# First tiles of a one-core encoder block: norm weights spread by TensorE, turnings placed inside the products

**Profiler page.** One profiled execution on the slowest core, in us unless ns is written; L12 is line 12 of the kernel. 1 busy time (PEld: TensorE's weight loads), 2 busy tenths in 40 slices (PEclk: granted clock), 3 DMA queues, 4 the chain that ended last, 5 costly groups with the idle time before them and its releaser, 6 DMA issues.

```text
span 1377.6 us, 18722 instructions
## 1 busy us (share of the span) xinstructions
PE 1361.4 (99%) x6644; PEld 1136.2 (82%) x6644; DVE 879.1 (64%) x1220; ACT 670.1 (49%) x1347; POOL 883.3 (64%) x624
## 2 busy tenths in 40 slices
PE   8999999999999999999999999999999999999998
PEld 7998888767987888888888888888888888888886
DVE  5799998787987798664278732233332333484878
ACT  6432243677686774354386433333333333544454
POOL 1598256335678986502355787777777773799653
PEclk9999999999999999999999999999999999999999
DMA  5676133333028554301535232333333225933454
GB/s 206 206 246 217 54 91 91 110 112 104 1 64 303 182 184 154 100 23 39 192 113 193 94 102 96 107 100 115 115 100 108 99 85 188 368 95 98 120 202 153
DMA packets 137756, 183.56 MB, mean 133 GB/s; under 512 B 10304, under 2 KB 82368, under 8 KB 137664
## 3 DMA queue, kind: packets, MB, share of 16 engines
q1 hardware_dynamic: 135360, 177.25, 39.0%
q10 hardware_dynamic: 2304, 5.13, 1.0%
HBM read 136.98 MB, written 45.35 MB: 132 GB/s over the span
## 4 chain that ended last, share of the span: by engine, by line
PE 88%; DVE 3%; ACT 3%; POOL 2%; DMA 2%; issue 1%; DVEq 0%; SPq 0%; ACTq 0%; POOLq 0%
PE ps L1441 26%; PE ps L1443 26%; PE ps L1442 26%; PE ps L1432 4%; PE ps L1948 2%; PE ps L1648 2%; PE ps L1615 2%; PE ps L1700 1%; DVE x L3830 1%; DMA raw<-o_sums 1%; DVE yf L3823 1%; POOL w_lo L1311 0%; POOL w_lo L1246 0%; POOL z L1265 0%; DMA raw<-in_w_in_dram 0%
## 5 line engine op out<-in xcount | busy, mean ns | idle before, releaser
L1441 PE MATMUL ps<-w_hi,t_hi 128*128 128x512 f32 (+2 forms) x576 | 219.4, 381 | 2.9 <-DVE y L3368 1.4
L1442 PE MATMUL ps<-w_lo,t_hi 128*128 128x512 f32 (+2 forms) x576 | 217.5, 378 | 0.0
L1443 PE MATMUL ps<-w_hi,t_lo 128*128 128x512 f32 (+2 forms) x576 | 217.5, 378 | 0.0
L1173 POOL TENSOR_TENSOR w_lo<-raw,w_hi 128x512 fp32r<-128x512 f32 (+1 forms) x52 | 82.7, 1597 | 95.7 <-ACT w_hi L2212 95.6
L1441 PEld LDWEIGHTS ps<-w_hi,t_hi 128*128 128x128 f32 x576 | 108.2, 188 | 21.8 <-issue 2.5
L1443 PEld LDWEIGHTS ps<-w_hi,t_lo 128*128 128x128 f32 x576 | 108.2, 188 | 17.7
L1442 PEld LDWEIGHTS ps<-w_lo,t_hi 128*128 128x128 f32 x576 | 108.2, 188 | 17.0
L1327 POOL TENSOR_TENSOR w_lo<-raw,w_hi 128x512 fp32r<-128x512 f32 x32 | 42.0, 1320 | 97.4 <-ACT w_hi L2688 97.4
L3732 DVE TENSOR_TENSOR ev<-ps,ev 128x512 f32<-128x512 f32 x21 | 14.5, 691 | 134.6 <-PE ps L1443 134.6
L2878 ACT ACTIVATE ev<-ps 128x512 f32<-128x512 f32 x63 | 37.4, 594 | 86.4 <-PE ps L1443 86.4
L2822 ACT ACTIVATE ws<-tables 128x512 fp32r<-128x512 f32 x42 | 26.4, 632 | 107.6 <-POOL tables L1349 107.6
(11 more groups left out here) (391 smaller groups left out, 4133.6 us busy)
## 6 DMA issues: line engine op xcount, KB each, us to landing
raw_a<-in_ffn_w_gu_dram SPq DMA_DIRECT2D x44, 256.0 KB, 3.1
raw_b<-in_ffn_w_gu_dram SPq DMA_DIRECT2D x44, 256.0 KB, 3.1
f_rows<-fs SPq DMA_DIRECT2D x44, 256.0 KB, 3.7
gain_b<-f_rows SPq DMA_DIRECT2D x39, 256.0 KB, 2.7
tables<-f_rows SPq DMA_DIRECT2D x38, 256.0 KB, 2.6
f_rows<-fa SPq DMA_DIRECT2D x33, 256.0 KB, 3.4
raw<-in_xa_wo_dram SPq DMA_DIRECT2D x32, 256.0 KB, 2.6
wd_rest<-in_ffn_w_down_dram SPq DMA_DIRECT2D x15, 512.0 KB, 6.6
```

The source lines that it names most:

```text
L1173: nc.gpsimd.tensor_tensor(w_lo[:, k, 0:width], raw[:, k, 0:width], w_hi[:, k, 0:width].bitcast(F32), ALU.subtract).then_inc(w_split, 1)
L1441: nc.tensor.matmul(out, a_hi, b_hi, start=start, stop=False, skip_group_check=onto)
L1442: nc.tensor.matmul(out, a_hi, b_lo, start=False, stop=False, skip_group_check=onto)
L1443: return nc.tensor.matmul(out, a_lo, b_hi, start=False, stop=stop, skip_group_check=onto)
```

**Timings so far.**

| | us |
|---|---|
| median of 3 runs | 1380.32 (1380.2 to 1381.08) |
| the profiled execution's own time | 1379.43 |
| its span in the profile | 1377.6 |
| TensorE (PE) busy | 1361.4 (99%) |
| VectorE (DVE) busy | 879.1 (64%) |
| GpSimd (POOL) busy | 883.3 (64%) |
| ScalarE (ACT) busy | 670.1 (49%) |

**Reference program.**

```python
def rms_norm(x, w):
    xf = x.astype(jnp.float32)
    y = xf * lax.rsqrt(jnp.mean(xf * xf, axis=-1, keepdims=True) + EPS)
    return (y * w.astype(jnp.float32)).astype(x.dtype)

# reference(), first lines (later: window attention, retention, cross-attention, SwiGLU)
    h = rms_norm(x, norm_mix_pre[l])
    z = h @ w_in[l]
```

**Patch.**

1. The norm weights come as one row of 1024 instead of a transfer that spreads them over 128 partitions. TensorE spreads the row by two matmuls with a row of ones into PSUM banks 2 and 3. VectorE reads them there for tiles 0 to 2, then copies them to `gain_a`, which tiles 3 to 7 use.
2. TensorE turns the first half of tile t+1 after six of the eight weight blocks of tile t, and the second half after the product. Both halves of tile 7 are turned at the first of these places. A product starts when the first half's low parts are there, and waits for the second half's before its fifth weight block (tile 7 waits for both at its start).
3. ScalarE and VectorE have other orders: the row sums of tile t+1 stand between the two halves of tile t; the norm of tile t+1 stands between the low parts of the two halves.
4. Tiles 0 to 2 are scaled by halves; 8 instead of 12 turnings of the identity come first.

```diff
-WARM_UP = 12
+WARM_UP = 8
+X_BY_HALVES = 3
+        ones_row = z[0:1, NT - 1, 2 * D:2 * D + P]
-            sp.dma_start(gain_a[:, :], rows(norm_mix_pre)).then_inc(ga_in, 16)
 # TensorE
+            def turn_x(t, *halves):
+                for half in halves:
+                    if half == 0 and t < X_BY_HALVES:
+                        pe.wait_ge(x_half, t + 1)
+                    else:
+                        pe.wait_ge(scaled, t + 1)
+                    if t >= 2:
+                        pe.wait_ge(dve_ev, 2 * (t - 2) + half + 1)
+                    for j in range(4 * half, 4 * half + 4):
+                        last = transpose_to(4 + 2 * (t % 2) + half, j % 4 * P, z[:, t, j * P:(j + 1) * P])
+                    last.then_inc(turned, 1)
             def first_piece(t):
-                pe.wait_ge(dve_ev, 2 * t + (2 if t else 1))
+                order = range(NK) if t < NT - 1 else [*range(RING, NK), *range(RING)]
+                pe.wait_ge(dve_ev, 2 * t + (1 if t < NT - 1 else 2))
...
                 for n, k in enumerate(order):
+                    if k == RING and t < NT - 1:
+                        pe.wait_ge(dve_ev, 2 * t + 2)
...
+                    if n == NK - 3 and t + 1 < NT:
+                        turn_x(t + 1, *((0,) if t + 1 < NT - 1 else (0, 1)))
+                if t + 1 < NT - 1:
+                    turn_x(t + 1, 1)
+            pe.wait_ge(set_up, 4)
+            pe.wait_ge(ga_in, 16)
+            for half in range(2):
+                nc.tensor.matmul(ps[:, 2 + half, :], ones_row[:, :], gain_a[0:1, half * 512:(half + 1) * 512],
+                                 start=True, stop=True).then_inc(set_up, 1)
+            pe.wait_ge(ident_in, 16)
             for i in range(WARM_UP):
-                transpose_to(3, i % 4 * P, ident[:, :])
-            turn_x(0)
-            first_piece(0)
-            turn_x(1)
-            for t in range(1, NT):
-                if t + 1 < NT:
-                    turn_x(t + 1)
+                transpose_to(1, i % 4 * P, ident[:, :])
+            turn_x(0, 0, 1)
+            for t in range(NT):
                 first_piece(t)
 # ScalarE
+            act.dma_start(gain_a[0:1, :], norm_mix_pre[0:1, :]).then_inc(ga_in, 16)
             act.dma_start(ident[:, :], identity).then_inc(ident_in, 16)
...
             hi_parts(TURNED["x"], t_hi, 0)
-            for k in range(RING, NK):
-                first_round(k)
+            first_round(4)
+            first_round(5)
             row_sums(1)
-            for t in range(2, NT):
-                row_sums(t)
-                hi_parts(TURNED["x"] + 2 * (t - 1), t_hi, (t - 1) * P)
-                first_out(t - 2)
-            hi_parts(TURNED["x"] + 2 * (NT - 1), t_hi, (NT - 1) * P)
+            first_round(6)
+            first_round(7)
+            for t in range(1, NT):
+                hi_parts(TURNED["x"] + 2 * t, t_hi, t * P, (0,))
+                if t + 1 < NT:
+                    row_sums(t + 1)
+                hi_parts(TURNED["x"] + 2 * t, t_hi, t * P, (1,))
+                if t + 1 < NT:
+                    first_out(t - 1)
 # VectorE
+            dve.wait_ge(set_up, 6)
+            invert(0)
+            x_normed_half(0, 0)
+            x_normed_half(0, 1)
+            x_lows(0, 0)
+            first_low(1)
+            x_lows(0, 1)
+            first_low(3)
+            first_low(5)
+            invert(1)
+            x_normed_half(1, 0)
+            first_low(7)
+            x_normed_half(1, 1)
+            x_lows(1, 0)
+            invert(2)
+            x_normed_half(2, 0)
+            x_lows(1, 1)
+            x_normed_half(2, 1)
+            for half in range(2):
+                nc.vector.tensor_copy(gain_a[:, half * 512:(half + 1) * 512], bank(2 + half)).then_inc(set_up, 1)
+            dve.wait_ge(set_up, 8)
+            for t in range(2, NT):
+                x_lows(t, 0)
+                if t + 1 < NT:
+                    x_normed(t + 1)
+                x_lows(t, 1)
```

More of the change, by code:

```diff
@@ L543, in build @@
         kv_in, KV_IN = (c_in, rope_in), (64, 16)
-        x_half, HALF_IN = half_in, 1
+        x_half, HALF_IN = half_in, X_BY_HALVES
         win_v = w_in[0].rearrange("(k p) m -> k p m", p=P)
@@ L1494, in turn_rows @@
                     last.then_inc(turned, 1)
[L1497 to L1502, removed]
+            def turn_x(t, *halves):
[9 more added lines that the diff above has]
+                    last.then_inc(turned, 1)
             def first_piece(t):
-                pe.wait_ge(dve_ev, 2 * t + (2 if t else 1))
+                order = range(NK) if t < NT - 1 else [*range(RING, NK), *range(RING)]
+                pe.wait_ge(dve_ev, 2 * t + (1 if t < NT - 1 else 2))
                 if t >= 4:
                     pe.wait_ge(z0_out, t - 3)
-                order = range(NK) if t < NT - 1 else [*range(RING, NK), *range(RING)]
                 for n, k in enumerate(order):
+                    if k == RING and t < NT - 1:
+                        pe.wait_ge(dve_ev, 2 * t + 2)
                     if t == 0:
-                        if k == RING:
-                            pe.wait_ge(dve_ev, 2)
                         if k % 2:
@@ L2162, in square_root, with hi_parts @@
                                      scale=1.0 / n).then_inc(rooted, 1)
-            def hi_parts(n, dst, col):
-                for half in range(2):
+            def hi_parts(n, dst, col, halves=(0, 1)):
+                for half in halves:
                     act.wait_ge(turned, n + half + 1)
@@ L3045, in invert, with lo_parts @@
                 dve.wait_ge(inverted, inversions)
-            def lo_parts(hi_count, n, hi, lo, col):
-                for half in range(2):
+            def lo_parts(hi_count, n, hi, lo, col, halves=(0, 1)):
+                for half in halves:
                     dve.wait_ge(act_ev, hi_count + half + 1)
@@ L3058, in _ @@
             nc.vector.memset(one[:, :], 1.0).then_inc(set_up, 1)
+            nc.vector.memset(ones_row, 1.0).then_inc(set_up, 1)
             def first_low(k):
@@ L3065, in first_low @@
                 nc.vector.tensor_tensor(lo, first_raw(k), hi.bitcast(F32), ALU.subtract).then_inc(first_odd, 1)
-            dve.wait_ge(ga_in, 16)
-            for t in range(NT):
-                invert(t)
[L3070 to L3082, removed]
@@ L3083, in _, with x_lows, x_normed_half @@
-            lo_parts(ACT_EV["x"] + 2 * (NT - 1), TURNED["x"] + 2 * (NT - 1), t_hi, t_lo, (NT - 1) * P)
+            def x_lows(t, half):
+                lo_parts(ACT_EV["x"] + 2 * t, TURNED["x"] + 2 * t, t_hi, t_lo, t * P, (half,))
+            def x_normed_half(t, half):
+                c = slice(half * 512, (half + 1) * 512)
+                nc.vector.scalar_tensor_tensor(out=z[:, t, c], in0=z[:, t, c], scalar=rstd[:, t:t + 1], in1=bank(2 + half),
+                                               op0=ALU.mult, op1=ALU.mult).then_inc((x_half, scaled)[half], 1)
@@ new lines, in x_normed @@
+            def x_normed(t):
+                invert(t)
+                nc.vector.scalar_tensor_tensor(out=z[:, t, 0:D], in0=z[:, t, 0:D], scalar=rstd[:, t:t + 1],
+                                               in1=gain_a[:, :], op0=ALU.mult, op1=ALU.mult).then_inc(scaled, 1)
+            dve.wait_ge(set_up, 6)
[6 more added lines that the diff above has]
+            first_low(3)
```

**Forecast.** TensorE was taken to bound the kernel; 5.5 us lost less 1.7 us gained made 3.8 us lost, taken a little lower because hops between engines are estimated: 1383.9 us, range 1381.6 to 1385.4.

**Outcome.**

| | before | after |
|---|---|---|
| median | 1380.38 us (1380.2 to 1381.08, 6 runs) | 1387.95 us (1387.15 to 1393.55, 6 runs) |
| span of the profiled execution | 1377.6 us | 1386.3 us |
| first matmul of the second stage (416 columns) starts at | 49.17 us | 57.15 us |

What follows compares the result with a forecast made beforehand.

Steps and rivals of the forecast that it cites:

- the direction: Whole kernel: slower by over 0.2% had chance 0.66, within 0.2% 0.28, faster by over 0.2% 0.06.
- a loss of 5.5 us: First stage: TensorE standing still, about 4.9 us in tiles 2 to 6 plus some 0.6 us at tile 7.
- the gain: Head and first products: 0.6 us earlier start plus 2.24 us of waits, less 1.1 us, gives 1.7 us won.
- The main cause: From tile 2 on: a 4.14 us chain to the second low parts against 3.31 us of TensorE work.
- tiles 2 to 6: TensorE stands still 0.8 to 1.1 us in each of these tiles, about 4.9 us lost.
- weight blocks that are rounded later: ScalarE puts tile 1's row sums ahead of rounding the last two weight blocks, costing about 1.1 us.
- The winning back: First two products and turnings: placing turnings inside products recovers 2.24 us of lost time, except about 1.1 us.
- The start: First product: without the transfer spreading the norm weights, it starts 0.6 us earlier than 10.23 us.
- tile 7: Turned whole only two weight blocks before its own product, it adds some 0.6 us of loss.
- the stage's loss reaches the end undiminished: After the first tiles TensorE stays busy, so whatever the first stage gains or loses should reach the kernel's end in full.

**Why the prediction had the direction right and the size wrong.**

The forecast was 1383.9 us, 3.5 us slower, as a loss of 5.5 us less a gain of 1.7 us. Measured were 1387.95 us, 7.6 us slower. By the trace the loss is larger than forecast by 1 us, and in place of the gain stands a further loss of 1.4 us. (A "turning" is the transposing of a tile by TensorE, "low parts" are what rounding leaves; a product needs the turned tile and its low parts.)

**The main cause, 5.6 us of the trace's 8.0, was foreseen.** From tile 2 on, the second half's low parts stand behind the next tile's norm, and that behind row sums that start only after the first half's copy. In the trace this is a chain of 4.16 us without TensorE in every tile, and the step from tile to tile (from one turning to the next) is 5.83 instead of 4.71 us. I had summed the chain to 4.14 us and forecast 4.9 us for tiles 2 to 6; five steps of 1.12 us more are 5.6 us. Moving the next tile's row sums and norm out of the way, in a kernel whose norm weights came by the transfer as before, took the median from 1386.86 to 1382.9 us and the step to 5.00 us: 4 us belong to the order itself.

**The step that failed is the gain.** I had put it together from a first product that starts 0.6 us earlier, and 2.24 us of waits in the first products won back, less 1.1 us for weight blocks that are rounded later. The winning back held, 1.3 us net against 1.1; the start and the pace, of which I took no account, turned the gain of 1.7 us into a loss of 1.4 us.

*The start.* The first product started 0.6 us later, not earlier (10.83 against 10.23 us). I had looked at the transfer that went away, and not at what TensorE now does in its place: two one-row matmuls take it from 2.92, when the row has landed, to about 6.6 us, the turnings of the identity come behind them, and the turning of tile 0 starts at 8.35 us, where it had started at 7.57. The first half of tile 0's norm was ready near 7.5 us before and near 7.6 us now, so what came last for that turning was TensorE itself. The size is partly luck: in the profile of the same head with the later tiles' norm moved, the row landed 0.64 us earlier (2.28 us), and the first product started at 10.19 us, level with before. None of the three profiles with the spread shows a start 0.6 us earlier.

*The pace.* Up to 15.69 us the matmuls of the first product came every 0.29 us instead of 0.16 us, 1.2 GHz by the column count. With 12 instead of 8 turnings of the identity and all else as in the changed kernel, the product started at the same time, ran at 0.16 us, and the stage ended 2.1 us earlier, although that kernel's time did not fall (1389.29 us). In the kernel before with nothing but 8 instead of 12 turnings, half of the product ran at 0.29 us as well; so the spread is not needed for it. Whether the number of turnings decides is open: in the profiles with 8 the first record of the clock stood at 15.88, 14.30 and 13.63 us, all inside the product; with 12 at 8.16, 8.85, 8.98 and 9.30 us, ahead of it, but once at 13.80 us. The 8.85 and the 13.80 come from two kernels in which TensorE does the same ahead of the product, so chance has a part. The Trainium skill ("TensorE: Matmul & The Clock Gate", Part 1: The HAM clock gate) says that the moment varies from run to run of the same kernel; no kernel was profiled twice here, but that pair fits. The Trainium skill (the same page, Part 4: PE-mode transpose) says that the full clock does not engage for turnings; here it did, as in four profiles nothing but turnings or one-row matmuls stood ahead of the rise.

**Placing the turnings inside the products came at a price of its own.** With the spread undone and the norm moved back, only the turnings inside the products and the order of the first tiles were left of the change, and that kernel took 1382.9 us, ratio to before 1.0022 (1.0013 to 1.0032): a loss. Its step is 5.00 against 4.71 us. Turning a tile only a quarter of a product ahead makes each product's first matmul meet a low part just made: 0.43 us instead of 0.16. Turned whole at the same place the step is 5.02 us, so it is the distance and not the halving. Before, tiles were turned a whole product ahead, and the low parts were done some 0.8 us before their product (31.18 against 31.97 us in one tile).

**Sum.** The trace of the changed kernel gives each term, counted from the starts of matmuls and turnings, with 3.84 us for a product and 0.87 us for a turning as TensorE's own work:

| us lost (minus: won) | forecast | measured |
|---|---|---|
| start of the first product | -0.6 | 0.6 |
| half pace of the first product | not in the sum | 2.1 |
| other waits up to the first turning of tile 2, less those before | -1.1 | -1.3 |
| tiles 2 to 6 | 4.9 | 5.6 |
| tile 7 | 0.6 | 0.9 |
| sum | 3.8 | 7.9 |

From 10.83 to 21.39 us TensorE has 7.6 us of work and took 10.6, so 3.0 us are lost, 2.1 of them to the pace; the kernel before lost 2.1 us in its whole stage. (The 2.24 us of the forecast mix a start from the timeline with one from the chain; on the timeline alone it is 2.1.) From 50.56 to 57.15 us it has 5.7 us of work and took 6.6.

**The way to the end.** That the stage's loss reaches the end undiminished held only in part, and that 7.98 us at the end of the stage and 7.6 us in the medians come so close is partly luck. Up to 360 us the matmuls of the changed kernel stay 7.7 us late; near 510 us another 1.1 us is lost, and this profile ends 8.7 us behind (1386.3 less 1377.6). In the six kernels tried behind it, the median is 0.6 to 3 us further from the kernel before than the loss at the end of the stage says. What is added far behind the change differs from profile to profile.

**What to carry to other kernels.**

Before moving work "inside" the bottleneck engine's stream, count the chain through the other engines from that work to its first use, and compare it with the work left in between: here 4.16 us of chain against some 3.3 us of matmuls, in every tile. In an engine that works in written order, work for the next round that stands ahead of work that this round waits for is part of that chain: moving it behind gave back 0.83 us a tile. And where a transfer is replaced by work of an engine, place that work in the engine's own order first: here the turning of tile 0 stood behind the one-row matmuls and the turnings of the identity.

**What the hardware showed beyond that.**

**A collision worth 1.7 us.** Between 359 and 368 us, far behind the change, VectorE and GpSimd start an operation within 0.04 to 0.34 us of each other. VectorE's and GpSimd's rows of the changed kernel:

```profile
367.19 0.75 DVE L3423 SCALAR_TENSOR_TENSOR z<-z,rstd,gain_b 128x512 f32<-128x512 f32 x1
...
367.24 2.92 POOL L1235 TENSOR_TENSOR rkT<-rqT,qtab 128x1024 f32<-128x1024 f32 x1 [1.18 <-PE ps L1685]
```

and of the kernel with the spread undone and the norm behind the low parts:

```profile
360.70 2.94 DVE L3415 SCALAR_TENSOR_TENSOR z<-z,rstd,gain_b 128x512 f32<-128x512 f32 x1
...
360.75 2.35 POOL L1235 TENSOR_TENSOR rkT<-rqT,qtab 128x1024 f32<-128x1024 f32 x1 [1.19 <-PE ps L1680]
```

With the same 0.05 us between the starts, either GpSimd's operation takes 0.57 us longer or VectorE's 2.2 us longer, and VectorE's then ends 0.5 us after GpSimd's. VectorE's was slow in four of the eight profiles: TensorE waits 2.2 us for low parts there, against 0.5 us in the kernel before, and is 1.7 us later. In the profiles of before and after it was fast. The Trainium skill ("SBUF — State Buffer", section "SBUF: two separate sides") says that the two engines lock one pair of ports for a whole instruction and the other blocks; the rows fit, as one of the two is always the longer. By the page the one that starts first gets the pair; by these records VectorE starts first in both cases, so recorded starts this close do not tell which engine it will be. That this widened the spread of the times (1382.17 to 1389.73 us with the norm moved and the spread kept) is likely, but only argued.

**TensorE's pace fell in mid-run.** With the norm moved and the spread kept, after the wait that this collision made:

```profile
378.00:380.00 2.00, 0.79 (x3) 0.69 (x4) 2.00 (x11) 0.90 (x2) 0.00 (x0) 0.88 0.00 0
380.00:382.00 2.00, 2.00 (x6) 1.57 (x5) 2.00 (x9) 1.49 (x3) 0.00 (x0) 0.50 0.00 0
```

By stretch again: TensorE waited 2.2 us and was busy 0.79 of 2 us, then the granted clock is 0.50, 1.2 GHz, which costs a further 1.6 us. The kernel with tiles turned whole shows the same at 379 us; the other two with the slow operation waited 2.2 us as well and do not show it.

**Open.** Near 505 to 512 us the profiles lose a further 0.1 to 3.4 us on TensorE against the kernel before (waits for the low parts of the memory weights; that these wait for their loads is read from the traces and was not tested). It was not tried what decides its size.
